# A hybrid decoder layer whose gate projections are moved in among the steps of the state-space branch

## What was changed

The twelve pieces of the front are used in another order: the four gate weights g0 to g3 come straight behind the state-space and pool inputs, and their sixteen projections are put among the steps of the state-space branch (transposes, B and C powers, states, kernels, pool mixing). The memory rows are read, normalised and transposed later; keys and values are projected during and after the state-space output. The pool projection is split like the gates. Each gate's sigmoid goes to one of four 512-column stages, from there by a GpSimd DMA to the DRAM tensor gate_d, and is loaded back in two halves before the merge. The subtractions of GpSimd are done by VectorE, and GpSimd's place in the list is taken by the DMA starts. The state-space kernels are stored in four pieces in place of one, and the four loads of B and C are started from another queue. SLOT_ORDER, the order of the ring's slots for the expert weights, changes too.

```diff
-        mem_tok = greg[:, 6144:8192].rearrange("p (t d) -> p t d", t=MT)
-        kern_sb = greg[0:SSM_C, 4096:8192].rearrange("p (g x) -> p g x", g=SSM_G)
-        vch = greg[:, 4096:6144].rearrange("p (g q) -> p g q", g=SSM_G)
-        stmp = greg[:, 6144:8192]
+        mem_tok = kvreg[:, 2048:4096].rearrange("p (t d) -> p t d", t=MT)
+        kern_sb = [greg[32 * r:32 * r + SSM_C, 4096:5120].rearrange("p (g x) -> p g x", g=8) for r in range(4)]
+        vch = memreg[:, :].rearrange("p (g q) -> p g q", g=SSM_G)
+        gstage = [greg[:, 6144 + SEQ * i:6144 + SEQ * (i + 1)] for i in range(4)]
...
+        gate_d = nc.dram_tensor("gate_d", [P, 16 * SEQ], f32, kind="Internal").ap()
...
         jobs("xT", 8, "dve")
-        ORDER.extend(("v", i, "act") for i in range(2))
+        job("v", 0, 1, "act")
         jobs("lam", 1, "dve")
+        job("v", 1, 2, "act")
         jobs("cT", 1, "act")
-        ORDER.extend(("v", i, "act") for i in range(2, 4))
-        jobs("zp", 4, "act")
+        job("v", 2, 4, "act")
+        jobs("vl", 8, "act")
+        job("zp", 0, 1, "act")
+        jobs("vch", 4, "act")
+        job("zp", 1, 4, "act")
+        jobs("bT", 8, "act")
+        job("gate", 0, 1, "act")
+        jobs("st", 4, "act")
+        job("gate", 1, 2, "act")
+        jobs("kern", 8, "act")
+        job("gate", 2, 8, "act")
+        jobs("mix", 4, "act")
+        job("gate", 8, 12, "act")
         jobs("memT", 4, "dve")
-        jobs("bT", 8, "act")
-        jobs("kern", 8, "act")
-        jobs("vl", 8, "act")
-        jobs("vch", 4, "act")
-        jobs("st", 4, "act")
-        jobs("mix", 4, "act")
-        jobs("kk", 4, "act")
+        job("gate", 12, 16, "act")
+        jobs("y", 8, "dve")
+        job("kk", 0, 2, "act")
+        jobs("yT", 4, "dve")
+        job("kk", 2, 4, "act")
+        jobs("glu", 4, "act")
         jobs("vv", 4, "act")
-        jobs("y", 8, "dve")
-        ORDER.extend(("gate", i, "act") for i in range(4))
-        jobs("yT", 4, "dve")
-        ORDER.extend(("gate", i, "act") for i in range(4, 8))
-        jobs("glu", 4, "act")
-        ORDER.extend(("gate", i, "act") for i in range(8, 16))
         jobs("bp", 8, "dve")
         jobs("bs", 8, "dve")
...
         FRONT = [("v", wcol(w_in, 1), ("v", 3)), ("z", wcol(w_in, 0), ("zp", 3)),
+                 ("g0", wcol(w_in, 2), ("gate", 3)), ("g1", wcol(w_in, 3), ("gate", 7)),
+                 ("g2", wcol(w_in, 4), ("gate", 11)), ("g3", wcol(w_in, 5), ("gate", 15)),
+                 ("toep", None, ("y", 7)),
                  ("k0", wcol(x_wkv, 0), ("kk", 1)), ("k1", wcol(x_wkv, 1), ("kk", 3)),
+                 ("glu", glu_w[0].rearrange("(k p) n -> p k n", p=P), ("glu", 3)),
                  ("v0", wcol(x_wkv, 2), ("vv", 1)), ("v1", wcol(x_wkv, 3), ("vv", 3)),
-                 ("toep", None, ("y", 7)), ("g0", wcol(w_in, 2), ("gate", 3)), ("g1", wcol(w_in, 3), ("gate", 7)),
-                 ("glu", glu_w[0].rearrange("(k p) n -> p k n", p=P), ("glu", 3)),
-                 ("g2", wcol(w_in, 4), ("gate", 11)), ("g3", wcol(w_in, 5), ("gate", 15)),
                  ("bp", br_pool[0].rearrange("(k p) n -> p k n", p=P), ("bp", 7)),
                  ("bs", br_ssm[0].rearrange("(k p) n -> p k n", p=P), ("bs", 7)),
...
-        SPLIT = ["k0", "k1", "v0", "v1", "g0", "g1", "g2", "g3", "bp", "bs", "o0", "o1", "q0", "q1", "w0", "w1"]
+        SPLIT = ["z", "g0", "g1", "g2", "g3", "k0", "k1", "v0", "v1", "bp", "bs", "o0", "o1", "q0", "q1", "w0", "w1"]
...
-        SLOT_ORDER = [2, 0, 3, 1, 4, 5]
+        SLOT_ORDER = [2, 0, 4, 1, 3, 5]
...
+                if name == "g1":
+
+                    sp.wait_ge(psum_filled, filled("vch", 3))
+                elif c >= RAW:
 
                     sp.wait_ge(psum_filled, filled(*FRONT[c - RAW][2]))
...
+                if name == "v0":
+
+                    for i in range(4):
+                        sp.wait_ge(gate_stored[i], 32)
+                    sp.dma_start(G_lo, gate_d[:, 0:4096]).then_inc(gates_loaded[0], 16)
+                if name == "o0":
+
+                    for i in range(4):
+                        sp.wait_ge(gate_stored[i], 64)
+                    sp.dma_start(G_hi, gate_d[:, 4096:8192]).then_inc(gates_loaded[1], 16)
...
+                if name == "g3":
+
+                    sp.wait_ge(psum_filled, filled("kern", 7))
+                    sp.wait_ge(pool_diff, POOL_G)
+                    sp.dma_start(mem_tok, mem[0].rearrange("(t p) d -> p t d", p=P)).then_inc(mem_loaded, 16)
...
-            def kv_weights_lo(name):
-                for c in range(2):
-                    half = slice(2048 * c, 2048 * (c + 1))
-                    s_ = CH[name] % RAW
-                    pool.wait_ge(weight_hi, 2 * SPLIT.index(name) + c + 1)
-                    pool.tensor_tensor(out=ring_r[s_][:, half], in0=ring[s_][:, half], in1=ring_r[hi_slot(name)][:, half],
-                                       op=ALU.subtract).then_inc(kv_lo, 1)
-
-            kv_weights_lo("k0")
-            kv_weights_lo("k1")
-            for c in range(2):
-                pool.wait_ge(mem_rounded, c + 1)
-                pool.tensor_tensor(out=mem_lo[:, 4 * c:4 * c + 4, :], in0=memT[:, 4 * c:4 * c + 4, :], in1=mem_hi[:, 4 * c:4 * c + 4, :],
-                                   op=ALU.subtract).then_inc(mem_split, 1)
-            kv_weights_lo("v0")
-            kv_weights_lo("v1")
+            def store_gates(lo, hi):
+                for m in range(lo, hi):
+                    pool.wait_ge(*drained("gate", m))
+                    pool.dma_start(gate_d[:, SEQ * m:SEQ * (m + 1)], gstage[m % 4]).then_inc(gate_stored[m % 4], 16)
+
+            store_gates(0, 2)
+            for r in range(4):
+                pool.wait_ge(*drained("kern", 2 * r + 1))
+                pool.dma_start(kern_d[8 * r:8 * r + 8, :, 7 * SSM_C:].rearrange("g c x -> c g x"), kern_sb[r]).then_inc(kern_stored, 16)
+            store_gates(2, 12)
 
             pool.wait_ge(psum_filled, filled("mix", 3))
             pool.dma_start(rw[:, :, 0:4], router_g_w[0].rearrange("(k p) n -> p k n", p=P)).then_inc(router_loaded, 16)
             pool.dma_start(rw[:, :, 4:20], router_e_w[0].rearrange("(k p) g n -> p k (g n)", p=P)).then_inc(router_loaded, 16)
+            store_gates(12, 16)
...
+            for i in range(8):
+                t, n = i // 2, i % 2
+                act.wait_ge(*drained("xT", i))
+                at_ = (slice(None), slice(4 * n, 4 * n + 4), slice(P * t, P * (t + 1)))
+                act.activation(u_hi[at_], uT[at_], ACT.Copy).then_inc(u_rounded, 1)
...
+            round_weights("z")
+            v_drained(2)
+            v_drained(3)
+            for l in range(LCH):
+                act.wait_ge(psum_filled, filled("vl", l))
+                act.activation(vj[:, :, LCH - 1 - l, :], bank_of("vl", l)[0:NCH, :].rearrange("p (g c) -> p g c", g=SSM_G),
+                               ACT.Copy).then_inc(act_drained, 1)
+            zp_drained(0)
+            for q in range(4):
+                act.wait_ge(psum_filled, filled("vch", q))
+                act.activation(vch[:, 8 * q:8 * q + 8, :], bank_of("vch", q)[:, :].rearrange("p (g q) -> p g q", g=8),
+                               ACT.Copy).then_inc(act_drained, 1)
+            round_weights("g0")
+            for m in range(1, 4):
+                zp_drained(m)
...
+            round_weights("g1")
+
+            def gates(lo, hi):
+                for m in range(lo, hi):
+                    act.wait_ge(psum_filled, filled("gate", m))
+                    if m >= 4:
+
+                        act.wait_ge(gate_stored[m % 4], 16 * (m // 4))
+                    act.activation(gstage[m % 4], bank_of("gate", m)[:, :], ACT.Sigmoid).then_inc(act_drained, 1)
+
+            gates(0, 1)
...
+            weights_lo("z")
...
+            dve.wait_ge(psum_filled, filled("v", 3))
+            for k in range(KD):
+                dve.wait_ge(u_rounded, 7 + k // 4)
+                lo_of(u_lo[:, k, :], uT[:, k, :], u_hi[:, k, :]).then_inc(u_split, 1)
+            scaled(bpow[:, :, 5:8, :], Bb, Bbw, 4, 3).then_inc(bpow_ready, 1)
+            dve.wait_ge(bpow_ready, 1)
             link(scaled(cpow[:, :, 0:4, :], Cy, Cw, 0, 4))
+            weights_lo("g0")
             scaled(cpow[:, :, 4:8, :], Cy, Cw, 4, 4).then_inc(powers_ready, 1)
...
+            weights_lo("g1")
...
+            weights_lo("g2")
...
+            dve.wait_ge(mem_squared, MT)
+            rstd(rs_m, ss_m, mem_rstd)
+            weights_lo("g3")
...
+            dve.wait_ge(kern_stored, 64)
+            for i in range(4):
+                t, n = i // 2, i % 2
+                transposed("memT", i, memT[:, 4 * n:4 * n + 4, P * t:P * (t + 1)], gain_mem[:, 4 * n:4 * n + 4])
+            weights_lo("k0")
+            for c in range(2):
+                dve.wait_ge(mem_rounded, c + 1)
+                lo_of(mem_lo[:, 4 * c:4 * c + 4, :], memT[:, 4 * c:4 * c + 4, :], mem_hi[:, 4 * c:4 * c + 4, :]).then_inc(mem_split, 1)
...
```

(206 more changed lines are left out.)

107 lines of the change are left out of this document (20 added, 87 removed).

## The program it belongs to

```python
u = rms_norm(h, norm_mix[l])
proj = u @ w_in[l]                       # 1024 -> 512 pool, 512 state-space, 2 x 1024 gates
z_pool, v_ssm, gate_logits = (the three parts of proj)
y_pool = pool_mixer(z_pool, pool_w[l], pool_scale[l])
y_s = s5_ssm(v_ssm, ...)                 # 32 groups of 16 channels, 64 complex states
y_s = gelu(y_s)
y_s = y_s * sigmoid(y_s @ glu_w[l] + glu_b[l])
gates = sigmoid(gate_logits)
merged = gates[..., :D] * (y_pool @ br_pool[l]) + gates[..., D:] * (y_s @ br_ssm[l])
h = h + merged @ w_out[l]
h = h + memory_cross_attention(rms_norm(h), rms_norm(mem), x_wq, x_wkv, x_wo)
h = h + hierarchical_moe(rms_norm(h), ...)   # 16 experts, top 2 of 4 in the top group
return rms_norm(h, norm_final)
```

## Baseline

| what | before |
|---|---|
| median of 3 runs | 914.52 us (912.92 to 914.68) |
| the profiled execution's own time | 916.36 us |
| span of that execution | 914.5 us |
| mean granted TensorE clock | 0.923 |
| TensorE matmuls busy | 788.7 us (86%) |
| VectorE busy | 604.2 us (66%) |
| ScalarE busy | 416.1 us (46%) |
| GpSimd busy | 125.3 us (14%) |
| chain that ended last | TensorE 71%, VectorE 13%, DMA 8% |

### Profiler output for the unedited kernel

The page is one execution under the profiler, slowest core; times in us unless marked ns, Lnnn a source line. Parts: engine busy times, 40 slices in busy tenths (PEclk is TensorE's granted clock), DMA queues, the critical chain, the costliest instruction groups (busy, mean ns, idle before and its releaser), DMA issues.

```text
span 914.5 us, 9298 instructions
## 1 busy us (share of the span) xinstructions
PE 788.7 (86%) x3726; PEld 598.0 (65%) x3726; DVE 604.2 (66%) x780; ACT 416.1 (46%) x465; POOL 125.3 (14%) x142
## 2 busy tenths in 40 slices
PE   3994789927999999998999996489999999999930
PEld 3442779717885888886876785367777777677720
DVE  5699909997233234727234746579889889888808
ACT  4233453250143422306244413167887877778612
POOL 4054202700000000000001000212611001100021
PEclk9998859967999999998999997699999999999975
DMA  9522002960625222514012058289999999999435
GB/s 288 173 92 92 13 1 93 87 193 1 220 91 183 92 93 93 200 40 173 20 73 93 1 201 320 92 293 388 360 334 401 382 387 399 402 375 427 170 112 200
DMA packets 43917, 174.82 MB, mean 191 GB/s; under 512 B 8160, under 2 KB 12832, under 8 KB 37664
## 3 DMA queue, kind: packets, MB, share of 16 engines
q1 hardware_dynamic: 31024, 150.74, 45.9%
q0 software_dynamic: 5200, 16.36, 5.5%
q10 hardware_dynamic: 7648, 7.10, 2.5%
HBM read 163.19 MB, written 14.92 MB: 195 GB/s over the span
## 4 chain that ended last, share of the span: by engine, by line
PE 71%; DVE 13%; DMA 8%; issue 4%; ACT 2%; POOL 2%; POOLq 0%; SPq 0%; DVEq 0%; ACTq 0%
PE bank L1503 67%; DMA slot<-in_exp_w_dram 5%; PE bank L1506 3%; DVE greg L943 3%; DVE hreg L943 2%; DVE kvreg L943 2%; POOL slot_r L506 1%; DMA hreg<-in_x_dram 1%; DMA greg<-z_d,idx_first 1%; DVE areg L943 1%; DVE slot_r L943 1%; DMA greg<-y_d,slot_i 1%; DVE newton L947 1%; DVE areg L1097 1%; ACT kvreg L697 0%
## 5 line engine op out<-in xcount | busy, mean ns | idle before, releaser
L1503 PE MATMUL bank<-slot_r 128*128 128x512 f32 (+1 forms) x576 | 173.4, 368 | 1.6 <-POOL slot_r L506 1.6
L1503 PE MATMUL bank<-slot_r,greg_r 128*96 128x512 f32 (+1 forms) x384 | 141.6, 396 | 0.0
L943 DVE TENSOR_TENSOR slot_r<-slot,kvreg_r 128x2048 fp32r<-128x2048 f32 x48 | 109.7, 2287 | 18.2 <-ACT kvreg_r L832 17.8
L943 DVE TENSOR_TENSOR slot_r<-slot,ureg_r 128x2048 fp32r<-128x2048 f32 x48 | 109.5, 2286 | 15.6 <-ACT ureg_r L832 15.2
L1503 PEld LDWEIGHTS bank<-slot_r 128*128 128x128 f32 x576 | 104.1, 189 | 19.8 <-POOL slot_r L506 1.8
L832 ACT ACTIVATE kvreg_r<-slot 128x2048 fp32r<-128x2048 f32 x48 | 91.7, 1915 | 17.7 <-PE bank L1503 16.5
L832 ACT ACTIVATE ureg_r<-slot 128x2048 fp32r<-128x2048 f32 x48 | 91.6, 1914 | 16.9 <-PE bank L1503 13.9
L1503 PE MATMUL bank<-kvreg_r,greg_r 128*96 128x512 f32 x256 | 85.6, 406 | 4.2 <-DVE greg_r L943 4.2
L1503 PE MATMUL bank<-ureg_r,greg_r 128*96 128x512 f32 x256 | 83.2, 396 | 0.3 <-DVE greg_r L943 0.2
L1503 PEld LDWEIGHTS bank<-slot_r,greg_r 128*96 128x96 f32 (+1 forms) x384 | 66.0, 172 | 22.8 <-issue 0.5
L943 DVE TENSOR_TENSOR slot_r<-slot,slot_r 128x2048 fp32r<-128x2048 f32 x24 | 53.9, 2286 | 34.1 <-ACT slot_r L666 34.0
(11 more groups left out here) (250 smaller groups left out, 1298.6 us busy)
## 6 DMA issues: line engine op xcount, KB each, us to landing
slot<-in_exp_w_dram SPq DMA_DIRECT2D x48, 2048.0 KB, 17.7
slot<-in_w_in_dram SPq DMA_DIRECT2D x6, 2048.0 KB, 13.4
slot<-in_x_wkv_dram SPq DMA_DIRECT2D x4, 2048.0 KB, 8.1
y_d<-greg ACTq DMA_DIRECT2D x16, 384.0 KB, 10.2
slot<-in_w_out_dram SPq DMA_DIRECT2D x2, 2048.0 KB, 8.0
slot<-in_x_wq_dram SPq DMA_DIRECT2D x2, 2048.0 KB, 10.0
slot<-in_x_wo_dram SPq DMA_DIRECT2D x2, 2048.0 KB, 7.7
hreg<-in_x_dram SPq DMA_DIRECT2D x4, 512.0 KB, 5.1
```

The costliest lines, as they stand in the source:

```text
L943: return V.tensor_tensor(out=o_, in0=a, in1=b, op=op)
L1503: return nc.tensor.matmul(o_, lhsT=l_, rhs=r_, start=first, stop=last)
```

## Measured

Run time went down by 7.1%.

| | before | after |
|---|---|---|
| median | 914.0 us (4 runs, 912.92 to 914.68) | 849.26 us (4 runs, 848.74 to 849.73) |
| ratio, 95% interval | | 0.9295 (0.928 to 0.931) |
| the profiled execution's own time | 916.36 us | 848.99 us |
| its span | 914.5 us | 847.2 us |
| mean granted TensorE clock | 0.923 | 0.955 |

The account below looks back on a forecast made before the run. The front was taken to bound the kernel up to about 397 us, TensorE leading most of its second half after waiting for VectorE's serial chain. Terms: -50 - 6 - 5 + 6 + 9 = -46 us, to 868 us, range 852 to 890.

Parts of the forecast that it names:

- Holes of 50 us filled: Front: gate projections, needing only the normalised input, move into TensorE's idle time, 16.5 + 23 + 10.5 = 50 us.
- GpSimd slows VectorE: VectorE's chain: some 38 us returned, about 25 us paid for subtractions and pool split; ends near 180 us, under the gates.
- Pool projection 6 us shorter: Pool projection on TensorE: 64 passes at 0.44 us become 96 at 0.23 us, 28 to 22 us.
- Lambda costs 6 us: One state-space input projection now waits for the lambda transposes, which VectorE has ready at 34 us; about 6 us lost.
- Slips of 9 us: Gate reloads put two 2 MB transfers ahead of weights; ACT and VectorE run a tighter schedule in program order; 9 us lost.
- A steadier clock, 5 us: A steadier clock was to give about 5 us.
- The experts shift whole: Behind the front: the experts move earlier as a whole; no term of their own in the sum.

## Review

### Why the prediction was wrong in size and right in direction

The prediction was a fall of 46 us, to 868 us with a range of 852 to 890; the fall was 64.7 us, to 849.26 us, just below the range. Its direction and the place of the gain were right. The steps that failed are two costs, 6 us for a wait on lambda and 9 us for slips, of which 1.5 us came, and one gain, 5 us for a steadier clock, which was some 16 us.

**The main cause.** TensorE used to wait for VectorE's serial chain (powers of lambda, recurrence) and then run the sixteen gate projections, which need nothing from that chain; now the gates run while VectorE works. Up to the middle of the output projection TensorE's idle time fell from 61.1 to 16.6 us, and its busy time by 22.0 us, mostly because the clock no longer falls. The order does most of this: with the changed order and GpSimd's subtractions put back the kernel took 850.3 us, where the kernel before took 914.3 us. That kernel has two smaller parts of the change as well, and by their measured sizes I estimate some 52 of its 64 us for the order. With seven eighths of the gate projections left out, 76 us of matmuls, the old order lost 47.5 us and the new one only 19.1 us.

**Holes of 50 us filled.** Forecast: 16.5 us of idle time between 80 and 115 us, 23 us between 188 and 211 us, and 10.5 us in which the chain of waits goes through GpSimd. The sum is nearly right, partly by luck: two of its errors cancel. The first hole goes on to 118.7 us, where TensorE waits 6.5 us for ScalarE, and holds 21.3 us. The third was hardly a hole: TensorE waited 1.6 us there and made 92 matmuls of the key projections in the rest, which a chain of waits does not show. Together 46.4 us; the recorded idle time fell by 44.5 us.

**GpSimd slows VectorE.** Forecast: some 38 us given back to the chain, about 25 us of new subtractions, the chain done near 180 us. Right in kind: a multiply of 5.95 us takes 1.76, the excess of all instructions held up in this way was 37 us, and the chain ends at 169.9 us in place of 211. But the 27.3 us of subtractions now in the chain are those of the pool and gate weights and of the input; the ones taken over from GpSimd all come behind it. What moved the chain's end further is that VectorE no longer waits 23.5 us for the states, and that the transposes of lambda, with which it starts, come 7.3 us earlier. With the subtractions moved to VectorE alone, in the old order, the kernel took 883.2 us, 32.0 less than the kernel before beside it. This is no second gain on top of the order: both shorten the same wait. In the new order, where GpSimd's subtractions fall behind the chain, who makes them is worth nothing that could be measured (850.3 and 849.3 us).

**Pool projection 6 us shorter.** Right: 27.2 us of fp32 matmuls (55.3 us for 128 before, 28.1 us for the 64 left) became 22.07 us, 5.1 less.

**Lambda costs 6 us.** Wrong, it costs nothing. The step read lambda's time, 34 us, off the old trace and took it to be fixed by VectorE. It was fixed by ScalarE's queue: starting the load of the imaginary part of B held it for 10.98 us, and the sines stood behind it. The change moves the four starts to the queue of the weights, so lambda is ready at 27.5 us, just when the first projection ends. With the starts put back the changed kernel took 856.4 us, 7.2 more. The diff showed the move, and the row of 10.98 us was in the trace; the prediction had a line for neither. Nor is the move a gain by itself: in the old order with VectorE's subtractions it brought nothing (884.1 and 883.2 us), as TensorE there makes the transposes of lambda only at 34.9 us.

**Slips of 9 us.** Wrong: TensorE waits 1.5 us in all between 28 and 331 us. The reloads of the sigmoids do stand ahead of weights, and the chain of waits passes at 215 us through the load behind the first of them, but the second half of the keys and the product with glu_w, computed meanwhile, cover it.

**A steadier clock, 5 us.** Right in kind, sized too small by 11 us: the granted clock of that part is 1.00 in place of 0.92. States, output products and pool mixing are 11.3 us cheaper, and the transposes that ran at 0.50 to 0.64 before some 4.4 us, which makes some 16. The largest part is the 64 state products, 13.9 us at 0.50 and 7.3 us at 1.00. They ran at the lower clock behind the idle time, so filling a hole also made the work behind it cheaper.

**The experts shift whole.** Right: 517.05 and 516.24 us behind the first half of the output projection.

Put together, for the part up to the middle of the output projection: holes, lambda and slips were forecast at -50 + 6 + 9 = -35 us, and idle time fell by 44.5 us. Pool projection and clock were forecast at -6 - 5 = -11 us, and busy time fell by 22.0 us, of which 5.1 are the pool projection, some 16 the clock and 1.0 the transposes of the input, which ran at the full clock in both kernels. That is 66.5 us between the two profiled executions, and 64.7 us between the medians.

### What to carry to other kernels

Where one engine sits out another's serial chain, look for work of its own that needs nothing of the chain, and move it in. What the engine regains is the idle time and, where the clock had fallen behind it, a part of the work that follows. Ask of every number taken from the old trace what set it before using it as a bound in the new order: here a time that looked like VectorE's was a DMA start on a third engine's queue. A piece of the chain of waits on another engine is not idle time of this one: read its busy time in the same stretch (10.97 of 12.50 us here). Two remedies for the same wait don't add: each was worth much alone (32 us for the subtractions) and one of them nothing once the other was there.

### What the runs showed of the hardware

The time for which the start of a load holds a queue is not set by its bytes alone. Kernel before, ScalarE's queue; then the changed kernel, the queue of the weights (start us, us):

```profile
15.63 0.71 ACTq L628 DMA_DIRECT2D kvreg<-in_ssm_b_re_dram  x1
...
16.37 10.98 ACTq L629 DMA_DIRECT2D kvreg<-in_ssm_b_im_dram  x1
```

```profile
3.26 2.59 SPq L411 DMA_DIRECT2D greg<-in_ssm_c_re_dram  x1
5.90 5.97 SPq L412 DMA_DIRECT2D greg<-in_ssm_c_im_dram  x1
11.91 3.41 SPq L413 DMA_DIRECT2D kvreg<-in_ssm_b_re_dram  x1
15.36 4.44 SPq L414 DMA_DIRECT2D kvreg<-in_ssm_b_im_dram  x1
```

The real and the imaginary part of B are of the same shape and pattern, and their starts took 0.71 and 10.98 us on one queue, 3.41 and 4.44 us on the other. What decides it I did not test; that it comes after other starts in short pieces is all that these rows show.

GpSimd pays for the company as well: two of its subtractions of 2048 columns took 11.95 us beside VectorE's two-input instructions, and 9.16 us in the changed order with the subtractions put back, where VectorE ran nothing beside them.
